# Sample retention with states as the moving operand, and state updates in row groups

**Profile.** The page is one execution under the profiler, slowest core; times in us unless marked ns, Lnnn a source line. Parts: engine busy times, 40 slices in busy tenths (PEclk is TensorE's granted clock), DMA queues, the critical chain, the costliest instruction groups (busy, mean ns, idle before and its releaser), DMA issues.

```text
span 1557.2 us, 28660 instructions
## 1 busy us (share of the span) xinstructions
PE 1511.1 (97%) x11845; PEld 1429.9 (92%) x11845; DVE 841.5 (54%) x958; ACT 660.1 (42%) x686; POOL 145.0 (9%) x271
## 2 busy tenths in 40 slices
PE   6999999999999999999999999999999999999995
PEld 5999999998777999999999999999987789999995
DVE  5555445456337665554365554454653467655541
ACT  4444336334216454443354443453441544544331
POOL 1000000333223000000000000013332300000000
PEclk9999999999889999999999999999999999999998
DMA  7555454786776545555555545457877636455450
GB/s 254 166 167 168 153 177 139 226 267 229 249 220 221 179 153 162 162 162 165 160 162 162 162 155 173 159 174 240 273 255 256 218 99 203 158 166 162 152 171 32
DMA packets 239953, 284.65 MB, mean 183 GB/s; under 512 B 7985, under 2 KB 222193, under 8 KB 239857
## 3 DMA queue, kind: packets, MB, share of 16 engines
q1 hardware_dynamic: 217840, 211.30, 42.6%
q0 software_dynamic: 21536, 70.67, 13.8%
q10 hardware_dynamic: 480, 1.33, 0.2%
HBM read 275.01 MB, written 8.26 MB: 182 GB/s over the span
## 4 chain that ended last, share of the span: by engine, by line
PE 87%; ACT 4%; DVE 4%; DMA 2%; issue 2%; POOLq 0%; POOL 0%; DVEq 0%; ACTq 0%
PE ps L733 25%; PE ps L735 24%; PE ps L734 24%; PE ps L864 3%; PE ps L874 2%; PE ps L947 2%; ACT w_hi L477 2%; DVE w_lo L1217 1%; PE ps L1001 1%; PE ps L985 1%; DMA attn_s<-in_state_ret 1%; PE ps L854 1%; DMA kv<-in_cache_v 0%; DMA kv<-in_cache_k 0%; PE ps L742 0%
## 5 line engine op out<-in xcount | busy, mean ns | idle before, releaser
L733 PE MATMUL ps<-h_hi,w_hi 128*128 128x288 f32 x2112 | 641.6, 304 | 9.1 <-DVE h_lo L1233 6.2
L734 PE MATMUL ps<-h_hi,w_lo 128*128 128x288 f32 x2112 | 627.2, 297 | 0.0
L735 PE MATMUL ps<-h_lo,w_hi 128*128 128x288 f32 x2112 | 625.4, 296 | 0.0
L1217 DVE TENSOR_TENSOR w_lo<-raw,w_hi 128x2048 fp32r<-128x2048 f32 (+2 forms) x204 | 441.8, 2166 | 283.5 <-ACT w_hi L477 283.4
L477 ACT ACTIVATE w_hi<-raw 128x2048 fp32r<-128x2048 f32 (+2 forms) x204 | 369.8, 1813 | 392.0 <-PE ps L735 389.3
L733 PEld LDWEIGHTS ps<-h_hi,w_hi 128*128 128x128 f32 x2112 | 400.1, 189 | 33.2 <-issue 27.5
L734 PEld LDWEIGHTS ps<-h_hi,w_lo 128*128 128x128 f32 x2112 | 401.1, 190 | 0.6
L735 PEld LDWEIGHTS ps<-h_lo,w_hi 128*128 128x128 f32 x2112 | 401.6, 190 | 0.0
L733 PE MATMUL ps<-arena,w_hi 128*128 128x288 f32 x704 | 208.1, 296 | 0.0
L734 PE MATMUL ps<-arena,w_lo 128*128 128x288 f32 x704 | 207.7, 295 | 0.0
L735 PE MATMUL ps<-arena,w_hi 128*128 128x288 f32 x704 | 207.2, 294 | 0.0
(11 more groups left out here) (201 smaller groups left out, 1383.3 us busy)
## 6 DMA issues: line engine op xcount, KB each, us to landing
raw<-in_w_ffn SPq DMA_DIRECT2D x104, 1024.0 KB, 5.3
raw<-in_w_in SPq DMA_DIRECT2D x44, 1024.0 KB, 6.1
kv<-in_cache_k POOLq DMA_DIRECT2D x128, 256.0 KB, 3.8
kv<-in_cache_v POOLq DMA_DIRECT2D x128, 256.0 KB, 4.3
raw<-in_w_ffn SPq DMA_DIRECT2D x32, 896.0 KB, 4.7
raw<-in_w_o SPq DMA_DIRECT2D x8, 1024.0 KB, 5.2
attn_s<-in_state_ret SPq DMA_DIRECT2D x8, 512.0 KB, 9.7
out<-attn_s SPq DMA_DIRECT2D x8, 512.0 KB, 3.2
```

Source lines behind the costliest of these rows:

```text
L733: pe.matmul(out, w, x, start=start, stop=False)
L734: pe.matmul(out, wl, x, start=False, stop=False)
L735: return pe.matmul(out, w, xl, start=False, stop=stop)
L1217: dve.tensor_tensor(w_lo[:, at, 0:n], raw[:, at, 0:n], w_hi[:, k % 2, 0:n].bitcast(F32), ALU.subtract)\
```

**Timings so far.**

- time, median of 3 runs (lowest, highest): 1561.3 us (1547.52, 1566.74)
- profiled execution: 1558.84 us, span 1557.2 us
- TensorE matmul busy: 1511.1 us (97%)
- VectorE, ScalarE, GpSimd busy: 841.5 us (54%), 660.1 us (42%), 145.0 us (9%)
- mean granted TensorE clock: 0.985
- DMA: 284.65 MB, mean 183 GB/s
- share of TensorE in the chain that ended last: 87%

**Task.**

```python
def retention_chunk(state, q, k, v):
    ...
    inner = jnp.einsum('bihd,bjhd->bhij', q, k) * dmat[None]
    o = jnp.einsum('bhij,bjhe->bihe', inner, v)
    o = o + jnp.einsum('bihd,bhde->bihe', q, state) * jnp.exp(lg[None, :] * (i[:, None] + 1.0))[None, :, :, None]
    k_dec = k * jnp.exp(lg[None, :] * (C - 1.0 - i[:, None]))[None, :, :, None]
    new_state = jnp.exp(lg * C)[None, :, None, None] * state + jnp.einsum('bjhd,bjhe->bhde', k_dec, v)
    return new_state, o
```

**Modification.** The read of the states has the 32 decayed query columns as the loaded operand, in four column groups, and the states of two sequences (256 columns) as the moving one. The result holds each query row against two states; ScalarE copies it to SBUF, and two products with a constant (`pick`) select the right half, transpose it and add it to the outputs. For the updates, the sample rows of keys and values stand in four copies on the partitions (made by `token_major` with four products for what was one transpose); each copy serves two sequences, as a row group of 32 partitions and 256 columns. One mask for all heads replaces one for each head.

```diff
-    c["batch"][:] = (r[:, None] // 4) == np.arange(DEC_BATCH)[None, :]
+    c["batch"][:] = (r[:, None] % TS) // 4 == 2 * (r[:, None] // TS) + np.arange(2)[None, :]
+    for n in range(2):
+        t = np.arange(TS)[None, :]
+        c["pick"][:, n * TS:(n + 1) * TS] = (r[:, None] % TS == t) & (t // 4 == 2 * (r[:, None] // TS) + n)
...
+        read_s = pair_flat[:, 896:1152]
...
-        v_masked = wk[0:TS, 2304:3328].rearrange("p (b e) -> p b e", b=8)
+        v_masked = wk[:, 2304:3328].rearrange("p (h n e) -> p h n e", h=H_R, n=2)
...
+                def ret_state_read(h):
+                    act.wait_ge(ret_read.sem, ret_read.after(layer, h + 1))
+                    act.activation(read_s, ps[:, 3, 0:2 * P], ACT.Copy).then_inc(ret_read_out.sem, 1)
...
-                def token_major(zc):
+                def token_major(zc, copies):
                     for c in range(4):
-                        for t in range(3):
-                            rows = P if t < 2 else TS
-                            last = pe.transpose(ps[0:rows, (2, 3, 7)[t], c * P:(c + 1) * P], z[:, zc + c, t * P:t * P + rows], ident)
+                        for t in range(2):
+                            pe.transpose(ps[:, 2 + t, c * P:(c + 1) * P], z[:, zc + c, t * P:(t + 1) * P], ident)
+                        if copies == 1:
+                            last = pe.transpose(ps[0:TS, 7, c * P:(c + 1) * P], z[:, zc + c, SEQ:T], ident)
+                        else:
+                            for j in range(copies):
+                                last = pe.matmul(ps[j * TS:(j + 1) * TS, 7, c * P:(c + 1) * P], z[:, zc + c, SEQ:T], ident, start=True, stop=True)
                     last.then_inc(tr_done.sem, 1)
...
-                def ret_outputs(h):
+                def ret_state_read(h):
 
                     pe.wait_ge(ret_in.sem, ret_in.after(layer, h + 1))
                     if h:
                         pe.wait_ge(ret_o_read.sem, ret_o_read.after(layer, h))
+                    pe.wait_ge(state_loaded[h % 2].sem, state_loaded[h % 2].after(layer, h // 2 + 1))
+                    for j in range(4):
+                        last = pe.matmul(ps[j * TS:(j + 1) * TS, 3, 0:2 * P], q_dec[h % 2], state[:, h % 2, 2 * j:2 * j + 2, :],
+                                         start=True, stop=True)
+                    last.then_inc(ret_read.sem, 1)
+
+                def ret_outputs(h):
+
+                    pe.wait_ge(ret_in.sem, ret_in.after(layer, h + 1))
+                    pe.wait_ge(ret_read_out.sem, ret_read_out.after(layer, h + 1))
...
-                    pe.wait_ge(state_loaded[h % 2].sem, state_loaded[h % 2].after(layer, h // 2 + 1))
-                    for b in range(DEC_BATCH):
-                        last = pe.matmul(ps[:, 3, SEQ + 4 * b:SEQ + 4 * b + 4], state[:, h % 2, b, :], qd[:, 4 * b:4 * b + 4],
+                    for n in range(2):
+                        last = pe.matmul(ps[:, 3, SEQ:T], read_s[:, n * P:(n + 1) * P], cst("pick", n * TS, (n + 1) * TS),
                                          start=False, stop=True, skip_group_check=True)
                     last.then_inc(ret_o.sem, 1)
 
                 def ret_states(h):
...
-                    for t in range(2):
-                        pe.matmul(ps[:, 6, 0:P], kd_tok[:, t, cols], vr_tok[:, t, cols], start=t == 0, stop=t == 1)
-                    for n in range(2):
-                        last = pe.matmul(ps[:, 4 + n, :], kd_tok[0:TS, 2, cols], v_masked[:, 4 * n:4 * n + 4, :], start=True, stop=True)
+                    for j in (0, 2, 1, 3):
+                        rows = slice(j * TS, (j + 1) * TS)
+                        if j == 1:
+                            for t in range(2):
+                                pe.matmul(ps[:, 6, 0:P], kd_tok[:, t, cols], vr_tok[:, t, cols], start=t == 0, stop=t == 1)
+                            pe.wait_ge(ret_even.sem, ret_even.after(layer, 2 * h + 2))
+                        last = pe.matmul(ps[:, 4 + j // 2, j % 2 * 256:(j % 2 + 1) * 256], kd_tok[rows, 2, cols], v_masked[rows, h, :, :], start=True, stop=True)
+                        if j % 2 == 0:
+                            last.then_inc(ret_even.sem, 1)
                     last.then_inc(ret_out.sem, 1)
...
                 value_unit(3)
+                ret_state_read(0)
                 ret_inner(1)
                 ret_outputs(0)
...
                 quarter(17, 0, 0)
+                ret_state_read(3)
                 value_unit(8)
                 quarter(17, 0, 1)
                 ret_outputs(3)
```

More of the change, by code:

```diff
@@ L80 @@
 C_SHAPES = (("ident", 128), ("ones", 128), ("heads", 128), ("causal", 384), ("pastb", P), ("pageb", N_PAGES), ("newb", 2 * TS),
-            ("decay", H_R * SEQ), ("kdecay", 3 * H_R), ("qdecay", H_R * TS), ("batch", DEC_BATCH),
+            ("decay", H_R * SEQ), ("kdecay", 3 * H_R), ("qdecay", H_R * TS), ("batch", 2), ("pick", 2 * TS),
             ("rank", 4), ("sdecay", H_R * TS))
@@ L273, in trunk @@
         inner_done = signal("inner_done", H_R)
+        ret_even = signal("ret_even", 2 * H_R)
+        ret_read = signal("ret_read", H_R)
+        ret_read_out = signal("ret_read_out", H_R)
         ret_in = signal("ret_in", H_R)
         ret_o = signal("ret_o", H_R)
-        ret_masked = signal("ret_masked", H_R)
+        ret_masked = signal("ret_masked")
         ret_o_read = signal("ret_o_read", H_R)
@@ L573, in k_transposed, with token_rows @@
                     act.activation(kT[:, u % 2, 2 * half, :], ps[:, 4, :], ACT.Copy).then_inc(kt_act.sem, 1)
-                def token_rows(n, tr, tok):
+                def token_rows(rows, tr, tok):
                     act.wait_ge(tr_done.sem, tr_done.after(layer, tr))
                     act.activation(tok[:, 0:2, :], ps[:, 2:4, :], ACT.Copy)
-                    act.activation(tok[0:TS, 2, :], ps[0:TS, 7, :], ACT.Copy).then_inc(tok_act.sem, 1)
+                    act.activation(tok[0:rows, 2, :], ps[0:rows, 7, :], ACT.Copy).then_inc(tok_act.sem, 1)
                 def sample_exp(g):
@@ L616, in _ @@
                     if u == 3:
-                        token_rows(0, 1, k_tok)
+                        token_rows(TS, 1, k_tok)
                     if u == 5:
-                        token_rows(1, 2, v_tok)
+                        token_rows(TS, 2, v_tok)
                     if u == 11:
@@ L622, in _ @@
                     if u == 14:
-                        token_rows(2, 4, vr_tok)
+                        token_rows(P, 4, vr_tok)
                 def prompt_exp(hb):
@@ L654, in _ @@
                 act.wait_ge(kv_stored.sem, kv_stored.after(layer, 4))
+                ret_state_read(0)
                 ret_output(0)
                 ret_state_p(0)
+                ret_state_read(1)
                 ret_output(1)
@@ L659, in _ @@
                 ret_state_p(1)
+                ret_state_read(2)
                 ret_output(2)
@@ L906, in _ @@
                         pe.wait_ge(new_read.sem, new_read.after(layer, 1))
-                        token_major(ZK)
+                        token_major(ZK, 1)
                     if u == 5:
@@ L910, in _ @@
                         pe.wait_ge(tok_act.sem, tok_act.after(layer, 1))
-                        token_major(ZV)
+                        token_major(ZV, 1)
                     if u == 10:
@@ L914, in _ @@
                         pe.wait_ge(tok_act.sem, tok_act.after(layer, 2))
-                        token_major(ZKR)
+                        token_major(ZKR, 4)
                     if u == 14:
@@ L918, in _ @@
                         pe.wait_ge(tok_dve.sem, tok_dve.after(layer, 1))
-                        token_major(ZVR)
+                        token_major(ZVR, 4)
                 def transpose_probs(g):
@@ L976, in ret_outputs @@
                         pe.wait_ge(ret_o_read.sem, ret_o_read.after(layer, h))
+                    pe.wait_ge(state_loaded[h % 2].sem, state_loaded[h % 2].after(layer, h // 2 + 1))
[6 more added lines that the diff above has]
+                    pe.wait_ge(ret_read_out.sem, ret_read_out.after(layer, h + 1))
                     cols = slice(h * D_R, (h + 1) * D_R)
-                    inn, inn_s, qd = inner[h % 2], inner_s[h % 2], q_dec[h % 2]
+                    inn, inn_s = inner[h % 2], inner_s[h % 2]
                     pe.matmul(ps[:, 3, 0:P], vr_tok[:, 0, cols], inn[:, 0:P], start=True, stop=True)
@@ L989, in ret_states @@
                 def ret_states(h):
-                    pe.wait_ge(ret_masked.sem, ret_masked.after(layer, h + 1))
+                    pe.wait_ge(ret_masked.sem, ret_masked.after(layer, 1))
                     if h:
@@ L1382, in key_rows @@
                     for t in range(3):
-                        rows = P if t < 2 else TS
+                        rows = P
                         last = dve.tensor_tensor(kd_tok[0:rows, t, :].rearrange("p (h d) -> p h d", h=H_R),
@@ L1445, in ret_operands, with ret_mask @@
```

(10 more changed lines are left out.)

**Effect.** The kernel now needs 0.5% less time.

The kernel after takes 1547.07 us (median of 20 runs, 1539.84 to 1554.13); the kernel before, measured beside it, 1554.45 us (20 runs, 1544.9 to 1576.47). The ratio is 0.995, 95% interval 0.9931 to 0.997: faster by about 7.4 us, which is inside 2%. The profiled execution after has a span of 1548.7 us, 8.5 us less than before, and a mean granted clock of 0.992 in place of 0.985.

A forecast was written before the change was run, and what follows sets the result against it. The prediction took TensorE, busy 97% of the span, to bound the kernel. Its terms, -8 - 8 + 2 + 3 - 4 = -15 us, gave 1546 us, range 1530 to 1560 us.

The forecast's parts named there:

- TensorE's queue sets the time here: Whole kernel, mixing stage included: TensorE busy 97% of the span, so what its queue loses comes off the end.
- the change stays within 2%: Whole kernel: chance 0.86 within 2%, 0.12 faster by over 2%, 0.02 slower.
- Reads: State reads (L985), 16.3 us before: 0.5 us for 256 columns plus 0.5 us picking a head, about 8 us less.
- Updates: State updates (L1001), 18.2 us before: two row groups at a time, about 1.3 us a head for 2.3, 8 us less.
- Copies: Sample row copies: sets of 0.27 us replace 16 transposes of 0.13 us, 2 us more.
- Waiting for states: First read, moved ahead of the next head's inner products: 2.5 us of new waiting, say 3 us with other heads.
- Clock: Lower clock behind the first two reads (12.4 us at 0.50, 5.7 us at 0.70) loses 8 us; 4 us counted back.
- the lower clock's going bring 2%: Whole kernel: for a gain over 2% the lower clock would have to vanish altogether; that gain's chance 0.12.

**Why the prediction was right in its number and wrong in its sum.**

The forecast was 1546 us and the median is 1547.07 us. That they lie so close is luck: the forecast took 15 us off 1561.3 us, the median of three runs of the kernel before that lay high, while over 20 runs that kernel takes 1554.45 us. The forecast gain was 15 us, the measured one 7.4 us. That TensorE's queue sets the time here, and that the change stays within 2%, was right. The sizes of the terms were not.

**The main cause of the gain is the granted clock, which the old state reads pulled down.** The old read of a head was eight products of four columns, each behind a full weight load; TensorE was busy all through them. By the clock records of one profiled execution each, TensorE was at the lower of its two levels (1.2 GHz for 2.4) for 34.1 us of the mixing stages before and for 10.2 us after. With the old reads merely widened to 96 columns (whose results went unused), at 16.2 us of busy time for 16.3 us and with the rest of TensorE's products as they were, no time at the lower level was left in those stages and the kernel took 1543.14 us, 0.7% less than before. With the new reads alone it took 1541.4 us (0.9% less); with the new copies and updates alone 1559.23 us, no different from before within its interval (0.9985 to 1.0061), at a granted clock of 0.86 and 0.87 in the two mixing stages, for 0.86 and 0.94 before. How the chip weighs thin products no run shows; that these products bring the lower clock on, and wide ones in their place do not, is shown.

The Trainium skill's page "TensorE: Matmul & The Clock Gate", section "HAM oscillation", lays a falling clock to waits of about 3 to 5 us for transfers between short bursts of products. That fits in kind what is left after the change, though the waits here are shorter: the clock falls right behind the 2.8 and 2.6 us of waiting for the first states, and no lower clock is left in the mixing stages once those waits are down to 0.4 and 0.3 us. It doesn't fit the kernel before, where the granted clock was 0.86 between 1180 and 1200 us with TensorE busy for all of the 20 us.

The parts, by queue time on TensorE (from the start of one product to the start of the next, idle time left out) within the two mixing stages. To compare work at the full clock, the table sets the old kernel with widened reads beside the new kernel with its first read moved later, as neither has time at the lower level in those stages. The clock's row is what the old kernel loses by the widening, less what the new one loses by the later read. The measured parts add up to the difference between the two profiled executions, 8.5 us, and not to the 7.4 us between the medians:

| part | forecast | measured |
|---|---|---|
| reads, with picks | -8 us | 14.75 to 4.56 + 3.93 = -6.3 us |
| updates, with prompt products | -8 us | 15.27 + 4.29 to 10.09 + 5.13 = -4.3 us |
| copies of the sample rows, with the transposes around them | +2 us | 10.92 to 17.04 = +6.1 us |
| neighbours | 0 | +2.0 us (rest of -2.5 us for the work in all) |
| waiting for the first states | +3 us | 0.3 to 5.4 = +5.1 us |
| clock | -4 us | -15.6 + 4.4 = -11.2 us |
| sum | -15 us | -8.5 us |

- **Reads: right, a little oversized.** The forecast put the new read of a head at 0.5 us and its two picking products at 0.5 us; at the full clock they took 0.57 + 0.49 us. The old cost was oversized: I took 16.3 us of busy time, which counts overlap with the neighbouring products (the widened reads were busy for 16.2 us at the full clock too), where the queue time was 14.75 us, 1.8 us a head.
- **Updates: mis-sized by half.** The row groups do overlap: the two pairs of products take 1.26 us a head, near the 1.3 us estimated. But the old 2.3 us a head, from 18.2 us of busy time over eight heads, held one head of 3.71 us at the lower clock; at the full clock it was 1.91 us. Placed between two pairs in row groups, the prompt products rose from 0.54 to 0.64 us a head besides.
- **Copies: the step that failed most.** I priced a set of four at 0.27 us, from the attention scores, in which such sets follow each other. Here each set stood between full transposes and took 0.36 us, and the transposes around the sets rose from 0.12 to 0.18 us each. With the four sets of a call (one use of `token_major`) grouped behind its eight full transposes, the same products took 2.04 us in place of 2.90 us.
- **Waiting for states: the place was right, one layer was missed.** I gave 2.5 us for layer 0 and half a microsecond for the rest; layer 0 waits 2.83 us, and layer 1 waits 2.58 us, nearly as much. The later heads never waited. With the first read behind one more quarter of a slab the waits fell from 5.4 to 0.7 us in all, and the kernel took 1541.4 us.
- **Clock: right in direction, a third of its size.** I read the fall behind the first two reads of layer 0 off the windows, and that thin work went; but I counted only 4 us since waits would stay. What they cost beside their own length is about 4.4 us, while the thin reads had cost 15.6 us over both layers. Nor would the lower clock's going bring 2%, as the forecast had it: with none left in the mixing stages the new kernel was 0.9% below the old one.

So without the clock the whole change is worth -2.5 + 5.1 = +2.6 us: the work it saves is eaten by copies, their alternation with transposes and an earlier wait. Its better half, the reads, gains 5.7 us more when it stands alone.

What stays open: the 2.0 us of the neighbours. Of it, 1.3 us lie in the third products of the weight blocks and 0.4 us in the inner products; why was not isolated. How much narrower than 96 columns a read may be before the clock falls was not tried.

**What to carry to other kernels.**

Look at the granted clock of the stretch behind each run of thin products, not only at idle time: products of a few columns behind full weight loads can cost as much again at the lower clock (here 15.6 us) as in their own row (15.3 us). Take the cost of a row from a stretch at the full clock before pricing its replacement. Products in column groups are cheap among their like (0.25 us a set of four) and dearer when they alternate with full ones (0.36 us, and the full ones rise too), so gather them; and moving a read ahead in the queue moves it ahead of its transfer too.

**What the runs showed that was not expected.**

- Giving a product more to do made the kernel faster: widening 64 reads (128 records) from 4 to 96 columns left their busy time at 16.2 us for 16.3 and took 34.1 us at the lower clock in the mixing stages down to none.
- The lower clock was also what made the kernel before vary. The 24 shorter of its 26 runs span 1546.38 to 1566.31 us at granted clocks of 0.993 to 0.979; with widened reads ten runs span 1542.0 to 1543.85 us at 0.995 to 0.996. Three runs, as the forecast had, were too few to start from.
- The narrow updates, in which 32 of 128 rows work, did not bring the clock down by themselves: with the old updates and the new reads there were 3.4 us at the lower level in the mixing stages, and those stood behind a wait of 2.39 us; with the old updates and the widened reads there were none.
- Going from full transposes to column groups four times cost 0.86 us more than doing it once, for the same eight transposes and four sets of copies.
